# Rounding the key slab before the sigmoid of the gates, with half of its remainder on VectorE, in an eight-core encoder step

## The chip, the cores and the metric

The kernel runs on the 8 cores of one Trainium2 chip (two dies of four cores). Every core executes the same program on its own part of the frames. The metric is the device time in microseconds (us) of the slowest core; smaller is better.

## What is computed

One inference step of a one-layer encoder trunk, for a prompt of 1024 frames and 8 running streams of 16 frames. All branches start from one projection of the normalised input; here it is cut to what matters:

```
h = _rmsnorm(x, norm_attn)
hq, hf, hi, hg, dq, dk, dv, mq, gl = _split_in(h @ w_in)
...
fg = lb + (1.0 - lb) * jax.nn.sigmoid(f.astype(jnp.float32))   # gates of the recurrence
logf = jnp.log(fg)
k = 1.0 - fg
...
w = p[:, :, 0] - lam * p[:, :, 1]                               # differential attention
```

`dq`, `dk`, `dv` are queries, keys and values of 8 attention heads, `hi` and `hf` the values and forget gates of a recurrence (HGRN2). After these come a merge of three branches and a feed-forward network with a short convolution.

## The kernel before

Every product with a weight is made in three terms on TensorE (PE). The weight is fetched in slabs of 128x2048 numbers. ScalarE (ACT) rounds a slab to a high part (`weight_hi`, `round_w`, L273), another engine subtracts that from the slab and so makes the remainder, the low part (`weight_lo`, `rest`, L279, written over the slab itself), and PE multiplies high by high, high by low and low by high. PE waits for a slab's low part in `w_parts` (semaphore `w_lo`). In the part of the program that matters here, all of a remainder is made by GpSimd (POOL, `rest_w`, 128x2048). Slabs from number `LATE` on are split: one half is made by POOL, the other by VectorE (DVE, `rest_w_dve`, 128x1024 each), and PE then waits for a second semaphore, `w_lo_dve`, too. Both halves wait only for the rounding.

There are two buffers for high parts here and three for slabs, used in turn. A rounding therefore waits until PE is done with the slab before the last one, and for the slab's own transfer.

The stage of the change is `window_phase`. It goes over four pairs of heads, p = 0 to 3. For each pair five slabs are used in this order: `DQ` (queries), `DK` (keys), `DV` (values), then `HI` and `HF_PAST` (values and forget gates of the recurrence; exchanged in the last pair). `slab(p, n)` is slab number 5p+n. The engines each run their own hand-written order, and all wait for each other by semaphores:

- PE ends a pair with the four products of the forget gates F0 to F3, the group's output, and the two query tiles of the next pair (`query_tile(p + 1, h)`, 48 matmuls of 256 columns). Then come the six key products K00 to K12 of the next pair (`product_k`, 24 matmuls of 346 or 348 columns each, L307 to L309), the decays of the previous pair, and the value rows.
- ACT copies F3 out of its bank (`forget`, L611), applies the sigmoid to the gates (`sigmoid`, L684, 128x1792) and only then rounds the key slab (`g.round_w(act, slab(p, 1))` at the head of the next pair's turn of the loop). Then it copies the query (L621, L623) and the key products (L611) out of their banks; after the third of these comes the logarithm of the gates (`log`, L688).
- POOL makes the remainder of the key slab first thing in a pair (`g.rest_w(pool, slab(p, 1))`), then the bias of the pair's first head (`own_bias`, L966).
- DVE begins a pair with `window_state(p - 1)`, which starts with `gates` (L805, L807, L809: the lower bound is applied to the sigmoid, and the keys 1 - f are made), followed by work that waits for the logarithm. Then it copies the value rows out.

A "change from one pair to the next" below is the stretch from F3 of pair p to K00 of pair p+1. There are three of them.

Of the kernel before, what the change touches and what calls it, by code (L numbers as in the profile page):

```python
# [21 lines left out]
P = 128  # L22
# [34 lines left out]
def slab_names():  # L57

    s = []
    for p in range(PAIRS):  # L60
        s += [(n, p) for n in ("DQ", "DK", "DV") + (("HI", "HF_PAST") if p < PAIRS - 1 else ("HF_PAST", "HI"))]
    s += [(n, j) for n in ("HF", "HQ", "MQ", "MK", "MV", "HG") for j in range(4)]
    for n in BRANCHES:
        for j in range(4):
            s += [("GL", n, j), ("WB", n, j)]
    s += [("WO", j) for j in range(4)] + [("UP", j) for j in range(FT)]
    s += [("DOWN", j, half) for j, half in DOWN_ORDER]
    return s
# [5 lines left out]
SLABS = slab_names()  # L74
SLAB_AT = {n: i for i, n in enumerate(SLABS)}

LATE = SLAB_AT["HF", 1]
# [3 lines left out]
def slab_width(n):  # L81
    return DOWN_K * P if SLABS[n][0] == "DOWN" else SLAB


def dve_share(n):
    return 0 if n < LATE else slab_width(n) // 2 // P * P


def flat(ap):
    return ap.rearrange("p a n -> p (a n)")  # L90
# [65 lines left out]
class Program:  # L156
# [129 lines left out]
            self.rested = n + 1  # L286

    def rest_w_dve(self, dve, until):
        for n in range(max(self.rested_dve, LATE), min(until, len(SLABS) - 1) + 1):
            self.rest(dve, n, slice(0, dve_share(n))).then_inc(self.w_lo_dve, 1)  # L290
            self.rested_dve = n + 1

    def w_parts(self, pe, name, n=SW, kt=KT):
        at = SLAB_AT[name]
        pe.wait_ge(self.w_lo, at + 1)
        if at >= LATE:
            pe.wait_ge(self.w_lo_dve, at + 1 - LATE)
        return [t[:, 0:kt * n].rearrange("p (k n) -> p k n", n=n)
                for t in (self.high[self.high_at[at][0]], self.low[self.stage_at[at][0]])]

# [214 lines left out]
def window_phase(g):  # L515
# [75 lines left out]
    def slab(p, n):  # L591
        return 5 * p + n

    with nc.Block() as block:
# [13 lines left out]
        def _(act):  # L608
            def evac(n, dst, cols, **kw):
                ps = R.ready(act, n)  # L610
                R.freed(act.activation(dst, ps[:, 0:cols], ACT.Copy, **kw), n)  # L611

            def query(p):

                n = f"Q.{p}"
                ps = R.ready(act, n)
                wide = ps.rearrange("p (h n) -> p h n", n=QW)[:, :, 0:LOC]
                for m in range(2):
                    half = slice(m * DH, (m + 1) * DH)
                    for s, a, w in ((0, OWN + DEC_S, HALO), (2, OWN, DEC_S)):  # L620
                        act.activation(qb[half, s:s + 2, m * DEC_S:m * DEC_S + w], wide[half, :, a:a + w], ACT.Copy,  # L621
                                       scale=DH ** -0.5)
                R.freed(act.activation(q[:], wide, ACT.Copy, scale=DH ** -0.5), n)  # L623

            def key(p, h, c):
                a, w = CHUNKS[c]
                if p:
                    act.wait_ge(sc_full, 3 * p)
                    act.wait_ge(k_out, 16 * p)
                evac(f"K{h}{c}.{p}", kt[:, h, a:a + w], w)  # L630

            def exp_own(p, h):
                u = 3 * p + h
                act.wait_ge(nm_r, u + 1)
                if u:
                    R.wait_full(act, f"WT01.{p}" if h else f"GT2.{p - 1}")
                for m in range(2):
                    ins = act.activation(pb[:, m, 0:SEQ], score[:, m, :], ACT.Exp, bias=nm[:, u % 2, m:m + 1],
                                         accum_out=sm[:, u % 2, m:m + 1])
                ins.then_inc(sc_free, 1)  # L640
# [34 lines left out]
            def forget(p, j):  # L675
                if j == 0 and p:
                    R.wait_full(act, f"S.{p - 1}")
                ts = PAST_PAIRS[j]
                evac(f"F{j}.{p}", flat(lf[:, ts[0]:ts[0] + len(ts), :]), len(ts) * SW)

            def sigmoid(p):
                for j in range(4):
                    R.wait_freed(act, f"F{j}.{p}")
                act.activation(lf[:], lf[:], ACT.Sigmoid).then_inc(sig_r, 1)  # L684

            def log(p):
                act.wait_ge(gate_r, 3 * p + 3)
                act.activation(lf[:], lf[:], ACT.Ln).then_inc(lf_r, 1)  # L688

            def decay(p, j):  # L690

                act.wait_ge(later_r, 5 * p + (1, 3, 5, 5)[j])
                n = f"R{j}.{p}"
                ps = R.ready(act, n)
                for k, t in enumerate(DECAYS[j]):
                    ins = act.activation(lf[:, t, :], ps[:, k * SW:(k + 1) * SW], ACT.Exp)
                R.freed(ins, n)

            def state(p):
                n = f"S.{p}"  # L700
                ps = R.ready(act, n)
                if p:
                    act.wait_ge(base_out, 16 * p)
                ins = act.activation(flat(base[:]), ps[:, 0:SW], ACT.Copy)
                R.freed(ins, n)
                R.wait_freed(act, n)
                act.dma_start(g.s["base_state"][:, 2 * p:2 * p + 2, :], base[:]).then_inc(base_out, 16)

            act.wait_ge(zeroed, 1)
            for p in range(PAIRS):  # L710
                g.round_w(act, slab(p, 1))
                if p:
                    act.wait_ge(sc_full, 3 * p)
                query(p)
                if p == 0:
                    act.wait_ge(lam_r, 1)
                    act.activation(lsum[:], lsum[:], ACT.Exp).then_inc(lexp_r, 1)
                for c in range(3):
                    key(p, 0, c)
                if p:  # L720
                    log(p - 1)
                g.round_w(act, slab(p, 2))
                for c in range(3):
                    key(p, 1, c)
                R.wait_freed(act, f"K00.{p}")
                R.wait_freed(act, f"K10.{p}")
                act.dma_start(g.o["dk"][p], kt[:, :, 0:OWN + DEC_S]).then_inc(k_out, 16)
                if p:
                    for j in range(4):
                        decay(p - 1, j)  # L730
                g.round_w(act, slab(p, 3))
                if p:
                    state(p - 1)
                exp_own(p, 0)
                if p == LAST:
                    forget(p, 0)
                    forget(p, 1)
                g.round_w(act, slab(p, 4))
                turned(p, 0, 0)
                if p == LAST:  # L740
                    forget(p, 2)
                turned(p, 0, 1)
                exp_own(p, 1)
                if p == LAST:
                    forget(p, 3)
                    sigmoid(p)
                else:
                    forget(p, 0)
                turned(p, 1, 0)
                turned(p, 1, 1)  # L750
                exp_group(p)
                g.round_w(act, slab(p, 5))
                if p < LAST:
                    forget(p, 1)
                for j in range(3):
                    group_turned(p, j)
                if p < LAST:
                    forget(p, 2)
                    group_out(p)
                    forget(p, 3)  # L760
                    sigmoid(p)
                else:
                    group_out(p)
# [6 lines left out]
        def _(dve):  # L770
# [107 lines left out]
            def window_state(p):  # L878
                gates(p)
                later_sums(p, 0, 5)  # L880
                for j in range(4):
                    decayed(p, j)
# [21 lines left out]

            for p in range(PAIRS):
                if p:
                    window_state(p - 1)
                for j in range(5):
                    rows_out(p, "V", j)
                if p == LAST:  # L910
                    last_pair(p)
                    break
                own_max(p, 0)
                rows_out(p, "I", 0)
                join(p, 0)
                rows_out(p, "I", 1)
                own_max(p, 1)
                rows_out(p, "I", 2)
                join(p, 1)
                rows_out(p, "I", 3)  # L920
                own_out(p, 0)
                group_max(p)
                rows_out(p, "I", 4)
                group_weights(p)
                own_out(p, 1)
                group_out(p)
# [1437 lines left out]
```

## Time and profile before

| what | us |
|---|---|
| median of three runs (1107.79 to 1115.48) | 1112.75 |
| the profiled execution | 1115.28 |
| its span, on the slowest core (core 1) | 1113.1 |
| spans of the eight cores | 1098.2 to 1113.1 |
| PE busy | 984.5 (88%) |
| DVE busy | 579.1 (52%) |
| ACT busy | 442.0 (40%) |
| POOL busy | 466.9 (42%) |

Times within the trace are microseconds from the span's start. A busy engine in the table is one whose instructions cover the time, not one at its peak: matmuls overlap, and TensorE's clock has a granted share in the profile's rows, where 1.00 is the level of 2.4 GHz and 0.50 that of 1.2 GHz. The span is shorter than the execution by what lies around it (2.2 us). An idle time in brackets behind an instruction stands before it, with what ended it.

### The profile page before, as it was taken

How to read it: one execution, taken by the hardware profiler on the slowest of the kernel's cores; microseconds unless marked ns; L12 is line 12 of the kernel's file. 1: busy time of each engine (PE TensorE's matmuls, PEld its weight loads, DVE VectorE, ACT ScalarE, POOL GpSimd, SP SyncE). 2: the span in 40 equal slices, each digit the busy share in tenths (PEclk: the TensorE clock that was granted, in tenths of full speed). 3: DMA queues.
4: the chain of work that ended last, by engine and by line, in shares of the span. 5: the costliest groups of instructions: out<-in, count | busy, mean ns of one | idle time of the engine just before them, and what ended most of it. 6: DMA issues, size and time to landing. Idle time of an engine off the chain costs nothing. (4 is left out here: it accounts for less than half of the span.)

```text
span 1113.1 us, 17829 instructions; the slowest of 8 cores (1098.2 to 1113.1 us)
## 1 busy us (share of the span) xinstructions
PE 984.5 (88%) x7522; PEld 934.4 (84%) x7522; DVE 579.1 (52%) x692; ACT 442.0 (40%) x577; POOL 466.9 (42%) x313
## 2 busy tenths in 40 slices
PE   5079998999989999899986968999999886988896
PEld 2079998999989999899976868998999886988796
DVE  5700523116132351314434898650469697799986
ACT  6411122402224114222425843431666455555544
POOL 0428313242225121421203667631377664566663
PEclk9999998999999999999997979896999898999989
DMA  8534122210222102131108715341577574566563
GB/s 262 104 108 138 50 82 81 81 49 18 83 81 92 54 8 113 39 91 49 39 11 272 266 60 190 116 151 74 190 247 256 200 264 152 195 225 225 175 201 109
DMA packets 31556, 144.73 MB, mean 130 GB/s; under 512 B 6080, under 2 KB 12224, under 8 KB 17654
## 3 DMA queue, kind: packets, MB, share of 16 engines
q1 hardware_dynamic: 25782, 130.53, 35.1%
q0 software_dynamic: 4032, 11.96, 3.7%
q8 instruction: 60, 0.98, 0.3%
q10 hardware_dynamic: 1664, 1.11, 0.3%
q14 instruction: 18, 0.15, 0.1%
HBM read 134.67 MB, written 8.91 MB: 129 GB/s over the span
## 5 line engine op out<-in xcount | busy, mean ns | idle before, releaser
L279 POOL TENSOR_TENSOR weight_lo<-weight_stage,weight_hi 128x1024 fp32r<-128x1024 f32 (+2 forms) x65 | 220.8, 3397 | 313.6 <-ACT weight_hi L273 313.6
L343 PE MATMUL banks<-weight_hi,h_hi 128*128 128x256 f32 x800 | 228.6, 286 | 0.0
L345 PE MATMUL banks<-weight_hi,h_lo 128*128 128x256 f32 x800 | 224.7, 281 | 0.0
L344 PE MATMUL banks<-weight_lo,h_hi 128*128 128x256 f32 x800 | 223.6, 279 | 0.0
L343 PEld LDWEIGHTS banks<-weight_hi,h_hi 128*128 128x128 f32 x800 | 150.4, 188 | 1.5 <-issue 0.8
L344 PEld LDWEIGHTS banks<-weight_lo,h_hi 128*128 128x128 f32 x800 | 151.3, 189 | 0.1
L345 PEld LDWEIGHTS banks<-weight_hi,h_lo 128*128 128x128 f32 x800 | 150.6, 188 | 0.0
L273 ACT ACTIVATE weight_hi<-weight_stage 128x2048 fp32r<-128x2048 f32 (+1 forms) x65 | 119.8, 1844 | 39.1 <-DMA weight_stage<-in_weights 18.9
L307 PE MATMUL banks<-h_hi,weight_hi 128*128 128x348 f32 (+2 forms) x256 | 84.0, 328 | 45.3 <-PEq L382 33.2
L325 PE MATMUL banks<-own_h_parts,weight_hi 128*128 128x292 f32 x266 | 81.1, 383 | 19.5 <-POOL weight_lo L279 8.3
L307 PEld LDWEIGHTS banks<-h_hi,weight_hi 128*128 128x128 f32 x256 | 51.5, 201 | 46.9 <-issue 34.2
L279 DVE TENSOR_TENSOR weight_lo<-weight_stage,weight_hi 128x1024 fp32r<-128x1024 f32 (+1 forms) x44 | 76.7, 1743 | 24.5 <-ACT weight_hi L273 23.7
L279 POOL TENSOR_TENSOR weight_lo<-weight_stage,weight_hi_late 128x1024 fp32r<-128x1024 f32 (+1 forms) x23 | 66.1, 2875 | 42.0 <-ACT weight_hi_late L273 42.0
L308 PE MATMUL banks<-h_lo,weight_hi 128*128 128x348 f32 (+2 forms) x256 | 83.3, 325 | 0.0
L309 PE MATMUL banks<-h_hi,weight_lo 128*128 128x348 f32 (+2 forms) x256 | 82.9, 324 | 0.0
L325 PEld LDWEIGHTS banks<-own_h_parts,weight_hi 128*128 128x128 f32 x266 | 58.5, 220 | 21.9 <-POOL weight_lo L279 8.8
L796 DVE COPY value_rows<-banks 128x512 f32<-128x512 f32 (+1 forms) x20 | 12.8, 639 | 108.2 <-PE banks L345 108.2
L326 PE MATMUL banks<-own_h_parts,weight_lo 128*128 128x146 f32 x252 | 62.4, 248 | 0.0
L326 PE MATMUL banks<-h_parts,weight_lo 128*128 128x148 f32 x238 | 55.9, 235 | 0.0
L325 PE MATMUL banks<-h_parts,weight_hi 128*128 128x296 f32 x196 | 50.6, 339 | 5.9 <-issue 5.9
L326 PEld LDWEIGHTS banks<-own_h_parts,weight_lo 128*128 128x128 f32 x252 | 55.0, 218 | 0.0
L279 POOL TENSOR_TENSOR weight_lo_late<-weight_stage_late,weight_hi 128x1024 fp32r<-128x1024 f32 (+1 forms) x15 | 39.4, 2627 | 36.9 <-ACT weight_hi L273 36.9
(390 smaller groups left out, 2471.7 us busy)
## 6 DMA issues: line engine op xcount, KB each, us to landing
weight_stage<-in_weights SPq DMA_DIRECT2D x76, 1024.0 KB, 5.2
weight_stage_late<-in_weights SPq DMA_DIRECT2D x18, 1024.0 KB, 5.3
weight_stage<-in_weights SPq DMA_DIRECT2D x12, 704.0 KB, 4.8
x_t<-in_x_t SPq DMA_DIRECT2D x8, 521.0 KB, 11.1
cached_k_t<-in_cache_k_t POOLq DMA_DIRECT2D x4, 1024.0 KB, 7.4
cached_v<-in_cache_v POOLq DMA_DIRECT2D x4, 1024.0 KB, 8.3
weight_stage_late<-in_weights SPq DMA_DIRECT2D x4, 704.0 KB, 5.2
scratch_bias_row<-bias_rows SPq DMA_DIRECT2D x1, 1536.0 KB, 11.2
```

The lines of the kernel that those rows point to most:

```text
L273: act.activation(self.high[high][:, 0:w], self.stage[slot][:, 0:w], ACT.Copy).then_inc(self.w_hi, 1)
L279: return eng.tensor_tensor(self.low[slot][:, part], self.stage[slot][:, part], self.high[high][:, part].bitcast(F32), ALU.subtract)
L307: pe.matmul(out, wh[:, k, c], xh[:, xk + k, cols], start=(first and k == ks[0]), stop=False)
L308: pe.matmul(out, wh[:, k, c], xl[:, xk + k, cols], start=False, stop=False)
L309: ins = pe.matmul(out, wl[:, k, c], xh[:, xk + k, cols], start=False, stop=(last and k == ks[-1]))
L325: pe.matmul(out, wh[:, k, c], both, start=(k == first), stop=False)
L326: ins = pe.matmul(out[:, 0:width], wl[:, k, c], high, start=False, stop=False)
L343: pe.matmul(out, xh[:, k, rows], wh[:, k, :], start=(k == 0), stop=False)
L344: pe.matmul(out, xh[:, k, rows], wl[:, k, :], start=False, stop=False)
L345: ins = pe.matmul(out, xl[:, k, rows], wh[:, k, :], start=False, stop=(k == KT - 1))
L796: R.freed(dve.tensor_copy(flat(dst[:, ts[0]:ts[0] + len(ts), :]), ps[:, 0:len(ts) * SW]), n)
```

## The change

```
 def dve_share(n):
-    return 0 if n < LATE else slab_width(n) // 2 // P * P
+    keys = n < LATE and SLABS[n][0] == "DK" and SLABS[n][1]
+    return slab_width(n) // 2 // P * P if n >= LATE or keys else 0
+
+
+def dve_count(n):
+    return sum(dve_share(m) > 0 for m in range(n + 1))
...
     def rest_w_dve(self, dve, until):
-        for n in range(max(self.rested_dve, LATE), min(until, len(SLABS) - 1) + 1):
-            self.rest(dve, n, slice(0, dve_share(n))).then_inc(self.w_lo_dve, 1)
+        for n in range(self.rested_dve, min(until, len(SLABS) - 1) + 1):
+            if dve_share(n):
+                self.rest(dve, n, slice(0, dve_share(n))).then_inc(self.w_lo_dve, 1)
             self.rested_dve = n + 1
...
         pe.wait_ge(self.w_lo, at + 1)
-        if at >= LATE:
-            pe.wait_ge(self.w_lo_dve, at + 1 - LATE)
+        if dve_share(at):
+            pe.wait_ge(self.w_lo_dve, dve_count(at))
...
                     group_out(p)
                     forget(p, 3)
+                    g.round_w(act, slab(p + 1, 1))
                     sigmoid(p)
...
             for p in range(PAIRS):
                 if p:
+                    g.rest_w_dve(dve, slab(p, 1))
                     window_state(p - 1)
```

The key slabs of pairs 1 to 3 (the first pair's number is 0 and leaves it out) are now split between POOL and DVE as the late slabs are. Their rounding stands on ACT behind the copy of F3 and ahead of the sigmoid; the call at the head of the next turn then finds nothing to do. The arithmetic and the number of matmuls and transfers stay the same. Line numbers of the changed kernel are higher by 5 to 8 in this part.

ACT at the change from pair 0 to pair 1, in the kernel before (`group_values` is the last row but one ahead of the sigmoid, `query` the copy of the next pair's query):

```order
L673 ACTIVATE group_values<-banks 128x128
L611 ACTIVATE log_forget<-banks 128x256
L684 ACT_TABLE_LOAD
L684 ACTIVATE log_forget<-log_forget 128x1792
L273 ACTIVATE weight_hi<-weight_stage 128x2048
L621 ACTIVATE query_blocks<-banks 64x2x2
```

and the same place in the changed kernel:

```order
L679 ACTIVATE group_values<-banks 128x128
L617 ACTIVATE log_forget<-banks 128x256
L278 ACTIVATE weight_hi<-weight_stage 128x2048
L690 ACT_TABLE_LOAD
L690 ACTIVATE log_forget<-log_forget 128x1792
L627 ACTIVATE query_blocks<-banks 64x2x2
```

The rounding has moved up past the sigmoid and the load of its function table; nothing else moved.

DVE at the same place, before (`diff_out` from 128x2x18 is the last work of pair 0, the rows of `log_forget` and `hgrn_keys` are `gates`):

```order
L871 COPY diff_out<-banks 128x128
L876 COPY diff_out<-banks 128x2x18
L805 TENSOR_TENSOR log_forget<-log_forget,lower_bound_pair 128x1792
L807 TENSOR_TENSOR log_forget<-log_forget,lower_bound_pair 128x1792
L809 TENSOR_SCALAR hgrn_keys<-log_forget 128x1792
```

and in the changed kernel:

```order
L878 COPY diff_out<-banks 128x128
L883 COPY diff_out<-banks 128x2x18
L284 TENSOR_TENSOR weight_lo<-weight_stage,weight_hi 128x1024
L812 TENSOR_TENSOR log_forget<-log_forget,lower_bound_pair 128x1792
L814 TENSOR_TENSOR log_forget<-log_forget,lower_bound_pair 128x1792
L816 TENSOR_SCALAR hgrn_keys<-log_forget 128x1792
```

DVE has one instruction more, ahead of `gates`. On POOL the second of two remainders of 128x2048 in a row becomes one of 128x1024; the first (the slab `DQ`) stays whole. PE and the queue of SyncE (SP), which issues the slabs' transfers, have the same rows as before.

## Rows read from the trace of the kernel before

**Rows 1.** Waits of PE, core 1, 60 to 600 us: total, times, longest.

```profile
PE banks L307 <- POOL weight_lo L279: 12.1, 3, 4.0
...
PE banks L1147 <- DVE hgrn_keys L832: 1.5, 1, 1.5
```

**Rows 2.** Timeline of PE, first change: start, duration, instruction [idle before].

```profile
184.68 0.29 PE L308 MATMUL banks<-h_lo,weight_hi 128*128 128x256 f32 x1
184.80 0.28 PE L309 MATMUL banks<-h_hi,weight_lo 128*128 128x256 f32 x1
189.12 0.66 PE L307 MATMUL banks<-h_hi,weight_hi 128*128 128x348 f32 x1 [4.04 <-POOL weight_lo L279]
```

**Rows 3.** Stretches after the wait: length, PE, PEld, DVE, ACT, POOL busy, PEclk, DMA.

```profile
189.10:191.00 1.90, 1.88 (x6) 1.88 (x7) 1.87 (x2) 0.00 (x0) 1.90 (x1) 0.50 0.05 22
...
194.00:195.00 1.00, 1.00 (x9) 1.00 (x7) 0.00 (x0) 0.00 (x0) 0.00 (x0) 1.00 0.00 0
```

**Rows 4.** Timeline of ACT at the first change.

```profile
179.17 0.39 ACT L611 ACTIVATE log_forget<-banks 128x256 f32<-128x256 f32 x1 [2.76 <-PE banks L345]
179.65 1.28 ACT L684 ACT_TABLE_LOAD   x1
180.94 1.70 ACT L684 ACTIVATE log_forget<-log_forget 128x1792 f32<-128x1792 f32 x1
182.55 1.90 ACT L273 ACTIVATE weight_hi<-weight_stage 128x2048 fp32r<-128x2048 f32 x1
185.17 0.52 ACT L621 ACTIVATE query_blocks<-banks 64x4 f32<-64x4 f32 x4 [0.72 <-PE banks L309]
...
195.44 0.46 ACT L611 ACTIVATE key_t<-banks 128x348 f32<-128x348 f32 x1 [9.33 <-PE banks L309]
199.28 0.46 ACT L611 ACTIVATE key_t<-banks 128x348 f32<-128x348 f32 x1 [3.38 <-PE banks L309]
...
203.58 1.28 ACT L688 ACT_TABLE_LOAD   x1
```

**Rows 5.** Timeline of ACT at the second and at the third change.

```profile
315.82 0.52 ACT L621 ACTIVATE query_blocks<-banks 64x4 f32<-64x4 f32 x4 [0.72 <-PE banks L309]
...
325.51 0.46 ACT L611 ACTIVATE key_t<-banks 128x348 f32<-128x348 f32 x1 [8.75 <-PE banks L309]
...
445.89 0.52 ACT L621 ACTIVATE query_blocks<-banks 64x4 f32<-64x4 f32 x4 [0.72 <-PE banks L309]
...
455.57 0.46 ACT L611 ACTIVATE key_t<-banks 128x348 f32<-128x348 f32 x1 [8.75 <-PE banks L309]
```

**Rows 6.** Timelines of DVE and of POOL at the first change.

```profile
184.74 6.21 DVE L807 TENSOR_TENSOR log_forget<-log_forget,lower_bound_pair 128x1792 f32<-128x1792 f32 x1
190.98 1.51 DVE L809 TENSOR_SCALAR hgrn_keys<-log_forget 128x1792 f32<-128x1792 f32 x1
...
184.53 4.54 POOL L279 TENSOR_TENSOR weight_lo<-weight_stage,weight_hi 128x2048 fp32r<-128x2048 f32 x1 [16.45 <-ACT weight_hi L273]
```

**Rows 7.** Timelines of DVE and of POOL in a later stage, split remainders.

```profile
598.90 3.44 DVE L279 TENSOR_TENSOR weight_lo_late<-weight_stage_late,weight_hi 128x1024 fp32r<-128x1024 f32 x1 [7.99 <-ACT weight_hi L273]
...
607.86 1.22 DVE L279 TENSOR_TENSOR weight_lo<-weight_stage,weight_hi 128x1024 fp32r<-128x1024 f32 x1 [2.95 <-ACT weight_hi L273]
...
607.90 3.38 POOL L279 TENSOR_TENSOR weight_lo<-weight_stage,weight_hi 128x1024 fp32r<-128x1024 f32 x1 [6.65 <-ACT weight_hi L273]
```

**Rows 8.** The key slab's transfer for pair 1: its issue, and issue to landing.

```profile
153.28 0.33 SPq L262 DMA_DIRECT2D weight_stage<-in_weights  x1
...
DMA to landing us min/median/max: 6.5/6.5/6.5
```

**Rows 9.** Longer stretches of core 1, columns as in rows 3.

```profile
100.00:180.00 80.00, 80.00 (x726) 76.33 (x725) 24.64 (x32) 16.76 (x26) 24.75 (x23) 1.00 0.24 77
...
576.00:579.00 3.00, 1.47 (x11) 1.09 (x11) 1.88 (x4) 0.82 (x3) 0.00 (x0) 1.00 0.00 0
...
706.00:724.00 18.00, 18.00 (x140) 17.76 (x140) 12.04 (x9) 5.63 (x5) 11.03 (x5) 0.84 0.45 132
```

## The prediction, made before the changed kernel was run

> **What bounds the kernel now.** I began with the page's shares of busy time: TensorE (PE) works 88% of the span and every other engine about half of it or less. So the question is where PE stands still or runs slowly. The second view was the waits of PE. In the stage of the change they hold one entry that concerns it: the first key product (L307) waits three times for the remainder made by POOL, 12.1 us in all [rows 1], once at each change from one pair of heads to the next. In PE's timeline the last matmul of the query starts at 184.80 and the first of K00 only at 189.12 [rows 2].
>
> The third view was the stretches with the granted clock, because a wait can cost more than its length. The clock is at full level (2.4 GHz) while PE is busy without a break, as in 100 to 180 us [rows 9]. After the idle 4.04 us it is at half level (1.2 GHz) from 189.1 to 191, and at full level again by 194 [rows 3]. So K00 is slow as well as late. I price both at once with ACT's copies out of the banks, each of which starts when PE has finished a product. From the query's copy to the copy of K00 it takes 195.44 - 185.17 = 10.27 us; the next copy, K01, comes after 199.28 - 195.44 = 3.84 us [rows 4]. K00 has the same 24 matmuls as K01, and without a wait and at full clock it would take 3.84 us too. The first change thus loses 10.27 - 3.84 = 6.43 us. The second loses 325.51 - 315.82 - 3.84 = 5.85, the third 455.57 - 445.89 - 3.84 = 5.84 [rows 5]. **Sum: 18.1 us**, of which 12.1 is waiting and 6.0 the slow clock after it (and the restart).
>
> What ends last there? ACT's order is copy of F3 at 179.17, table load, sigmoid to 182.64, rounding 182.55 to 184.45 [rows 4]; POOL's remainder runs from 184.53 to 189.07 [rows 6], and PE starts 0.05 later. The chain is ACT, then POOL, then PE. Nothing in it waits for a transfer.
>
> **The change, step by step.** *The rounding moves up.* It follows the copy of F3, which ends at 179.56. Before, neighbours on ACT overlap by about 0.1 us (182.64 against 182.55), so it starts at 179.48 to 179.56 and ends 1.90 later, at about 181.4: 3.1 us earlier than 184.45. May it start there? It needs the high buffer that PE has used for the gates, whose last product is F3; the copy of F3 waits for that same product, so this costs nothing. It also needs its own slab: issued at 153.28, landed 6.5 later at 159.8 [rows 8], 19.7 us before it is wanted. No transfer is moved by this, since SP's transfers are released by PE's products and not by ACT.
>
> *The remainder is split.* Two halves of 128x1024 take the place of one 128x2048 of 4.54 us [rows 6]. This kernel has the pair of halves later on. There DVE starts at 607.86 and takes 1.22; POOL starts at 607.90 and shows 3.38, so that both are done 3.42 after the first started [rows 7]. The other order costs as much: a DVE half that comes second shows 3.44 [rows 7]. These rows say that the two do not run side by side: 3.4 is one after the other, 1.2 and some 2.2. L807 shows it in the stage itself, where it takes 6.21 us while POOL's remainder runs [rows 6]. So the halves are worth 4.54 - 3.42 = 1.12 us, and not half of 4.54, which would be 2.27.
>
> The Trainium skill, "SBUF — State Buffer", section "SBUF: two separate sides", says that VectorE operations with two SBUF inputs and GpSimd's share one port pair that is locked for a whole instruction. By that rule the split buys only what VectorE is faster, as the rows say; by a view in which the two share nothing, the remainder would be ready about a microsecond earlier.
>
> *When the key slab is ready.* 181.4 + 0.05 + 3.42 = 184.85 to 184.95. PE issues the query's matmuls every 0.12 us (184.68, 184.80) [rows 2], so the first of K00 could go at 184.92. These meet within 0.1 us. I take no wait, and for the bounds 0 below and 0.5 us above at each change. The path is 3.1 + 1.1 = 4.2 us shorter, and the wait from 184.92 to 189.12 is 4.2: both parts of the change are needed for all of it.
>
> *Is the clock kept?* If PE stands for 0.1 us or less, the stretch before it was full and the clock should stay full. A nearby row bounds a larger remainder of the wait: PE's wait of 1.5 us for L832 [rows 1] lies in 576 to 579, where the granted clock is 1.00 throughout [rows 9]. The bound on the other side is the 4.04 us that did bring half clock. What is left of the wait, at most 1 us even if a step slips, is nearer to the first. So I take the full 6.0 us for the clock.
>
> *What is pushed back.* The sigmoid with its table load comes behind the rounding: 181.4 + 1.28 + 1.70, about 184.5 in place of 182.64. The query's copy wants ACT at 185.17, so ACT is free in time. DVE's `gates` start at 184.5 to 184.9, when POOL's half lets go. L807, alone, needs about 6.21 less the POOL remainder's 4.3 of overlap, so 2 us; L805 the same; L809 1.5 [rows 6]; with POOL's short bias instruction between them they end by 191.5, while before they ended at 190.98 + 1.51 = 192.49. The logarithm asks for them with its table load at 203.58 [rows 4], now 6.4 earlier, at 197.2: 5.7 us of cover are left. If that cover went, ACT would stop at the logarithm, behind which the rounding of the value slab and the copy of K10 are queued. DVE's own half costs 1.2 us in 3.2 us in which DVE only waited for the sigmoid; behind it in its queue is only `gates`. PE's second wait (`w_lo_dve`) ends within the 3.42 already counted. The other slabs, the logarithm and the decays are released by PE's key products or the copies of these, so they move forward with them, and the 18.1 us should reach the end.
>
> **Sum.** 3 x 4.04 for the waits and 6.0 for the clock, 18.1 in all, less 0 to 1.5 for what is left of a wait. The profiled execution took 1115.28 (span 1113.1), which gives 1097.2 (span 1095.0). It lies 2.5 above the median of the runs, 1112.75; from there the time is 1094.7, and I say **1095**.
>
> **Rivals.**
> *A wait is left, the clock holds.* If the halves were no faster than the whole (4.54 in place of 3.42), the slab would be ready 1.1 us late three times: 14.8 saved, 1098. For it: the two ends meet with nothing to spare. Against it: rows 7, in both orders. Chance 0.12.
> *The clock falls all the same*, at this place or some microseconds later, because PE had rested less before: only 12.1 is saved, 1100.6. For it: the fall is the chip's decision and its place within a stretch is not fixed by the program. Against it: 80 us of busy PE with 1.00 throughout [rows 9]. Chance 0.08.
> *The change does not bring its effect.* The rounding, next in ACT's order, would wait for its transfer, or `gates` would be late for the logarithm, and PE would stand there in place of here: 1107 to 1113. Against it stand 19.7 us of slack for the transfer and 5.7 for `gates`. Chance 0.05.
> *Slower: the clock is lowered in the middle of dense work.* In 706 to 724 PE is busy all the time, yet the mean granted clock is 0.84, which costs 0.16 x 18 = 2.9 us [rows 9]. A PE that no longer pauses between pairs could meet this in the window stage. To end 1% above before, it has to eat 18.1 + 11.1 = 29.2 us, that is 29.2 / 0.16 = 183 us at this clock; from 113 us on the gain is gone. Against it: in this stage PE already runs 80 us at a time without a break and keeps 1.00. Chance 0.03.
>
> The Trainium skill, "TensorE: Matmul & The Clock Gate", section "Seeing it yourself", describes a current limit that takes a die to 13/16 of the clock when three of its cores run dense matmuls, for as long as they do. By that rule this rival would be the normal case; the row of 100 to 180 us disagrees with it for this stage.
>
> **How the numbers follow.** My forecast has 0.72, the rivals 0.12, 0.08, 0.05 and 0.03. The runs before spread from 1107.79 to 1115.48, about 4 us to each side of the median, which the forecast takes over: 1091 to 1099. With the first two rivals and two more microseconds below, for a fall of the clock elsewhere that may be missed, the range is 1089 to 1101. A measurement of this kernel can tell about 1% (11.1 us) from no change. Faster by more than that (below 1101.6) are the forecast and the first two rivals, less a little for scatter: 0.91. Within 1%: 0.06. Slower: 0.03.
>
> **What would show it.** Right: PE's waits no longer hold POOL's remainder at the key products, or with under 0.3 us each; the time from the query's copy to that of K00 is 3.8 to 4.2 us; the granted clock is 1.00 around all three changes; the rounding starts 0.1 us or less after the copy of F3; DVE's and POOL's halves add to 3.4; the logarithm follows the third key copy at once. Wrong would be a pair of halves above 4 us, a half clock after K00 begins, or a new wait of PE of over a microsecond between 185 and 583 us.

## The result, and the profile after

| what | before, us | after, us |
|---|---|---|
| ratio of the times, with its 95% interval | 1 | 0.9854 (0.9814 to 0.9894) |
| the same at the median before (1113.07 in four runs) | 1113.07 | 1096.8 |
| the profiled execution | 1115.28 | 1095.66 |
| its spans by core | 1098.2 to 1113.1 | 1081.3 to 1093.9 |
| mean of the eight spans | 1104.3 | 1088.7 |

The changed kernel is 1.5% faster. Of its four executions two (1095.66 and 1096.78) enter the ratio; in the others (1135.25 and 1145.41) one die ran at a lower clock than the other, as it also did in some executions of the kernel before beside the later experiments (up to 1202.06), and such executions are left out everywhere below.

The views below are of core 6, the slowest core of the changed kernel. First the waits of PE from 60 to 560 us (total, times, longest), against [rows 1]:

```profile
PE banks L313 <- PEq L388: 35.2, 1, 35.2
PE banks L313 <- DMA rows_after<-in_rows_after: 1.2, 1, 1.2
```

L313 is L307 of the kernel before. The first row is the start of the stage, which the kernel before has too; the second ends at 72.1 us, ahead of the first change, and two cores of the kernel before show it as well (0.8 and 0.3 us). The three waits for POOL's remainder are no longer there. PE's timeline where the query ends and K00 begins, against [rows 2]:

```profile
186.75 0.29 PE L314 MATMUL banks<-h_lo,weight_hi 128*128 128x256 f32 x1
186.88 0.28 PE L315 MATMUL banks<-h_hi,weight_lo 128*128 128x256 f32 x1
187.02 0.42 PE L313 MATMUL banks<-h_hi,weight_hi 128*128 128x348 f32 x1
187.28 0.32 PE L314 MATMUL banks<-h_lo,weight_hi 128*128 128x348 f32 x1
```

K00 follows the query after 0.14 us, and its second matmul takes 0.32 us; the first of K00 took 0.66 before and 0.42 now. The granted clock, against [rows 3] (length, then PE, PEld, DVE, ACT and POOL busy, PEclk, DMA share, GB/s):

```profile
100.00:187.00 87.00, 87.00 (x784) 83.29 (x783) 27.07 (x35) 21.78 (x28) 28.22 (x25) 1.00 0.32 88
187.00:200.00 13.00, 13.00 (x83) 12.98 (x82) 5.39 (x3) 2.94 (x9) 3.01 (x2) 1.00 0.27 92
```

It is 1.00 right through the change of pairs, and so it is on all eight cores from 100 to 560 us. ACT, against [rows 4]:

```profile
181.25 0.38 ACT L617 ACTIVATE log_forget<-banks 128x256 f32<-128x256 f32 x1 [2.76 <-PE banks L351]
181.53 1.91 ACT L278 ACTIVATE weight_hi<-weight_stage 128x2048 fp32r<-128x2048 f32 x1
183.45 1.28 ACT L690 ACT_TABLE_LOAD   x1
184.75 1.71 ACT L690 ACTIVATE log_forget<-log_forget 128x1792 f32<-128x1792 f32 x1
187.25 0.52 ACT L627 ACTIVATE query_blocks<-banks 64x4 f32<-64x4 f32 x4 [0.80 <-PE banks L315]
...
191.23 0.46 ACT L617 ACTIVATE key_t<-banks 128x348 f32<-128x348 f32 x1 [3.03 <-PE banks L315]
195.06 0.46 ACT L617 ACTIVATE key_t<-banks 128x348 f32<-128x348 f32 x1 [3.37 <-PE banks L315]
...
199.36 1.28 ACT L694 ACT_TABLE_LOAD   x1
```

The rounding stands directly behind the copy of F3 and the sigmoid behind it. From the query's copy to that of K00 it is 3.98 us in place of 10.27. DVE and POOL at the same place, against [rows 6]:

```profile
183.47 1.23 DVE L284 TENSOR_TENSOR weight_lo<-weight_stage,weight_hi 128x1024 fp32r<-128x1024 f32 x1 [1.88 <-ACT weight_hi L278]
186.48 2.37 DVE L812 TENSOR_TENSOR log_forget<-log_forget,lower_bound_pair 128x1792 f32<-128x1792 f32 x1 [1.79 <-ACT log_forget L690]
188.88 2.44 DVE L814 TENSOR_TENSOR log_forget<-log_forget,lower_bound_pair 128x1792 f32<-128x1792 f32 x1
191.36 1.09 DVE L816 TENSOR_SCALAR hgrn_keys<-log_forget 128x1792 f32<-128x1792 f32 x1
...
183.51 3.45 POOL L284 TENSOR_TENSOR weight_lo<-weight_stage,weight_hi 128x1024 fp32r<-128x1024 f32 x1 [13.35 <-ACT weight_hi L278]
```

The halves are done 3.49 us after DVE started, and the gates end at 192.45, 6.9 us before the table load of the logarithm.

For comparing kernels I use one stretch: from ACT's copy of F3 to its copy of K00. Both wait for PE alone, so a busier ACT in between does not shift them. Without any wait and at full clock it is 6.0 (F3 to the query's copy, [rows 4]) + 3.84 = 9.84 us. Eight cores with three changes each give 24 values:

| kernel | wait of PE, us | the stretch, us | mean sum of three |
|---|---|---|---|
| before | 4.04 | 15.45 to 16.95 | 47.6 |
| after | under 0.1 | 9.97 to 10.00 | 30.0 |

The window stage is 17.6 us shorter. A longer stretch says the same: from the first change's copy of F3 to ACT's first row behind the window stage (`mixed<-diff_out`, L1345 before, L1353 after) it is 404.9 us before and 387.3 after, on the mean of the eight cores. The mean of the spans fell by 15.6 and the slowest core's by 19.2: on the mean of the cores, what comes ahead of that stretch was 1.1 us longer and what comes behind it 0.8 in these two executions, and the cores differ among themselves by some microseconds.

### The profile page after: what moved, and what is told of

Same layout as the page of the kernel before. It is cut to its first block and busy times, and to the rows that moved or that the text cites. A ratio compares the mean times of both kernels' runs of the same rounds, so it can differ in the third digit from the quotient of the medians.

```text
span 1093.9 us, 17832 instructions; the slowest of 8 cores (1081.3 to 1093.9 us)
## 1 busy us (share of the span) xinstructions
PE 970.4 (89%) x7522; PEld 921.5 (84%) x7522; DVE 573.3 (52%) x695; ACT 441.8 (40%) x577; POOL 462.3 (42%) x313
## 5 line engine op out<-in xcount | busy, mean ns | idle before, releaser
L284 POOL TENSOR_TENSOR weight_lo<-weight_stage,weight_hi 128x1024 fp32r<-128x1024 f32 (+2 forms) x65 | 216.0, 3324 | 301.5 <-ACT weight_hi L278 301.4
L313 PE MATMUL banks<-h_hi,weight_hi 128*128 128x348 f32 (+2 forms) x256 | 81.2, 317 | 36.4 <-PEq L388 35.2
L284 DVE TENSOR_TENSOR weight_lo<-weight_stage,weight_hi 128x1024 fp32r<-128x1024 f32 (+1 forms) x47 | 84.5, 1799 | 24.1 <-ACT weight_hi L278 23.2
L313 PEld LDWEIGHTS banks<-h_hi,weight_hi 128*128 128x128 f32 x256 | 49.1, 192 | 37.8 <-issue 36.2
L314 PE MATMUL banks<-h_lo,weight_hi 128*128 128x348 f32 (+2 forms) x256 | 80.6, 315 | 0.0
L315 PE MATMUL banks<-h_hi,weight_lo 128*128 128x348 f32 (+2 forms) x256 | 80.3, 314 | 0.0
## 6 DMA issues: line engine op xcount, KB each, us to landing
x_t<-in_x_t SPq DMA_DIRECT2D x8, 521.0 KB, 11.2
```

The costliest lines, as they stand in the source:

```text
L284: return eng.tensor_tensor(self.low[slot][:, part], self.stage[slot][:, part], self.high[high][:, part].bitcast(F32), ALU.subtract)
L313: pe.matmul(out, wh[:, k, c], xh[:, xk + k, cols], start=(first and k == ks[0]), stop=False)
L314: pe.matmul(out, wh[:, k, c], xl[:, xk + k, cols], start=False, stop=False)
L315: ins = pe.matmul(out, wl[:, k, c], xh[:, xk + k, cols], start=False, stop=(last and k == ks[-1]))
```

## The experiments

**One part of the change alone.** Is it the earlier rounding, the second engine, or only both? The rounding alone, on the kernel before:

```
                     group_out(p)
                     forget(p, 3)
+                    g.round_w(act, slab(p + 1, 1))
                     sigmoid(p)
```

> The kernel before with only the rounding moved ahead of the sigmoid; POOL makes the whole remainder (4.54 us). Theory (chain of ACT, then POOL, then PE): high part ready 1.9 us after the copy of F3, remainder 4.54 later, so PE waits about 1.1 us at each of the three changes. The clock stays full after so short a wait, as after the 1.5 us wait for L832: query copy to K00 copy 3.84 + 1.25 = 5.1 us. Saved 18.1 - 3 x 1.25 = 14.3 us, ratio 0.987. Rival (any idle PE lowers the clock): the wait is 1.1 but K00 is 2 us slow, copy to copy 7 us, saved 8 to 9 us, ratio 0.992. Rival (L805 and L807, now later, collide with POOL and lengthen its remainder): POOL shows over 5 us.

The stretch is 11.11 to 11.14 us in all 24 places, sum 33.4: 14.2 of the 17.6 us are saved. Two executions took 1099.20 us (the profiled one) and 1108.02; for the ratio it was run again:

> Only the rounding moved, once more for an interval, beside the changed kernel. From the traces it saves 47.6 - 33.4 = 14.2 us of the window stage where the changed kernel saves 17.6: ratio 0.987, between 0.983 and 0.991, and 3.4 us (0.3%) above the changed kernel. Rival (the split's second engine matters more than its 1.1 us): 6 us or more above it.

The stretch is again 11.12 to 11.14, and the ratio 0.982 (0.968 to 0.996); the interval is too wide for the 3.4 us, which only the traces show. PE's waits of this kernel (first run), and POOL's remainder beside the displaced first step of the gates on DVE:

```profile
PE banks L307 <- POOL weight_lo L279: 3.0, 3, 1.0
```

```profile
184.87 3.50 DVE L806 TENSOR_TENSOR log_forget<-log_forget,lower_bound_pair 128x1792 f32<-128x1792 f32 x1 [4.89 <-ACT log_forget L684]
...
181.90 4.59 POOL L279 TENSOR_TENSOR weight_lo<-weight_stage,weight_hi 128x2048 fp32r<-128x2048 f32 x1 [13.35 <-ACT weight_hi L273]
```

Three waits of 1.0 us and no slow K00 at any of them. POOL does not get longer (4.59 against 4.54); DVE pays for the collision, as L806 shows 3.50 us where one alone takes 2.02.

The halves alone, that is the changed kernel without the line above:

```
                     group_out(p)
                     forget(p, 3)
-                    g.round_w(act, slab(p + 1, 1))
                     sigmoid(p)
```

> The changed kernel with the rounding back behind the sigmoid; the halves stay on VectorE and POOL. Theory (the halves run one after the other, 3.42 us in all): high part ready at the same time as before, remainder 1.1 us earlier, PE waits 2.9 to 3.0 us at each change in place of 4.04. What the clock does after 3 us is not shown by any row so far: if it falls as after 4.04, 3.4 us are saved (ratio 0.997), if it holds, 9.4 us (0.9915). Rival (halves side by side): ready 2.3 us earlier, wait 1.8 us. DVE now makes its half ahead of the first step of the gates, which so far ran in front of the remainder: gates end about 1 us later or earlier, without effect.

PE waits 2.9 us three times:

```profile
PE banks L313 <- POOL weight_lo L284: 8.7, 3, 2.9
```

So the halves bring 1.1 us and not 2.3: one after the other, as I held. The stretch takes two values, 13.0 in 9 places and 14.5 in 14, and once 15.75, sum 42.0: 5.5 us saved, and a ratio of 0.9962 (0.9925 to 0.9999). The clock fell at 15 of 24 waits, and stayed at 1.00 behind the other 9, a mixture that neither of the two expected cases names. The two values in one kernel, second change, cores 0 and 7, each from 300 to 330 us:

```profile
300.00:330.00 30.00, 27.12 (x226) 26.52 (x215) 9.03 (x5) 10.38 (x16) 6.42 (x3) 0.94 0.22 76
...
300.00:330.00 30.00, 27.11 (x246) 26.38 (x245) 9.04 (x5) 8.06 (x14) 6.43 (x3) 1.00 0.22 76
```

The PE is busy for the same time, but at 0.94 of the clock on core 0 and 1.00 on core 7. Nor does the half clock always begin with the product. The second change on core 1, where K00 starts at 316.61:

```profile
316.60:317.60 1.00, 0.99 (x6) 0.99 (x7) 1.00 (x1) 0.00 (x0) 1.00 (x1) 1.00 1.07 451
318.60:320.60 2.00, 2.00 (x9) 2.00 (x8) 2.00 (x1) 0.00 (x0) 0.99 (x2) 0.50 0.06 14
```

In 8 of the 15 slow places the first microsecond of K00 is at 1.00 like this, and the half clock (0.50) follows behind it. The parts together save 17.6 where the two alone save 14.2 + 5.5 = 19.7: whichever comes first already takes most of the clock's loss away.

**Putting the wait back.** In the changed kernel each key slab of pairs 1 to 3 is rounded two or three times in a row (the second kernel has 2 where the diff has 1), with nothing else altered:

```
             if before is not None:
                 act.wait_ge(self.full, self.slab_used[before])
+            for _ in range(1 if n < LATE and dve_share(n) else 0):
+                self.act.done(act, act.activation(self.high[high][:, 0:w], self.stage[slot][:, 0:w], ACT.Copy))
```

> The changed kernel with each key slab of pairs 1 to 3 rounded twice in a row, so the high part is ready 2.0 us later and everything else stands where it is in the changed kernel. Theory: wait of PE 2.0 to 2.2 us at each change and nothing else but the clock. Clock held: query copy to K00 copy 6.0 us. Clock fallen: 8 us or a little less. In sum over the changed kernel 6.3 us, or up to 12. The sigmoid ends 2 us later too and may delay the query copy by 1.3 us, which PE would not notice.

PE waits 1.8 us, and the stretch is 11.88 to 12.20 in 19 places and 13.4 to 13.7 in 5, sum 36.9. (Seven of the 19, all at the second change, lie 0.3 us above the rest at full clock; no run explains this.) It is 7.0 us above the changed kernel, of which 3 x 1.95 = 5.9 is the later high part. My "query copy to K00 copy" does not serve here, since ACT is late with the query's copy; the stretch from F3 does. This one execution took 1118.11, some 14 us more than the stretch explains (1096.8 + 7.0). The slowest cores lost it in a later stage: on cores 0 and 1 (spans 1112.2 and 1116.3) the granted clock was 0.81 and 0.80 for 68 us while PE worked densely, and 0.2 x 68 is 13.6; on core 2 (1098.2) it was 1.00. From 654 to 722 us, core 1 first, then core 2:

```profile
654.00:722.00 68.00, 67.93 (x529) 66.91 (x528) 45.06 (x35) 25.40 (x27) 42.72 (x15) 0.80 0.48 155
```

```profile
654.00:722.00 68.00, 64.27 (x576) 62.83 (x575) 50.20 (x36) 26.63 (x28) 44.04 (x16) 1.00 0.49 171
```

> As before with the slab rounded three times in a row, high part 4.0 us later than in the changed kernel: the wait of the kernel before is put back by other means. Theory (18 us are the wait of 4 us and the clock after it, three times, and nothing else of the new order counts): PE waits 4.0 to 4.2 us, query copy to K00 copy 9.7 to 10.3 us, time within 2 us of the kernel before, ratio 0.998 to 1.002. Rival (the gain comes in part from the new order of the rest, for instance gates that no longer collide with POOL): time stays 3 us or more below the kernel before although the wait is back.

PE waits 3.7 us, a third of a microsecond less than before the change (the high part is 3.9 later than in the changed kernel, not 4.2), and the stretch is 15.2 to 16.5 in 23 places and 13.8 in one, sum 46.1. Ratio 0.9998 (0.9957 to 1.0038): with the wait back the gain is gone, although ACT, POOL and DVE still run in the new order. The interval, some 4 us to each side, is too wide to exclude the rival's 3 us; the traces do it. The sum of the stretches is 1.5 us below that of the kernel before (47.6), and the longer stretch, from the first F3 to behind the window stage, is 1.5 below it too (403.4 against 404.9): the new order brings nothing there of its own.

The five lengths of the wait, in order (a slow K00 is one in which the granted clock falls to 0.50):

| wait of PE, us | kernel | slow K00 in 24 places |
|---|---|---|
| 1.0 | rounding alone (both runs) | 0 and 0 |
| 1.8 | rounded twice | 5 |
| 2.9 | halves alone | 15 |
| 3.7 | rounded three times | 23 |
| 4.04 | before | 24 |

The 24 places of a row come from one execution each (two for the first row). Against a place with the same wait and full clock, a slow K00 costs 1.5 us in most cases and up to 2.7. A wait has a price at full clock too: with the rounding alone the stretch is 11.12, which is the 9.84, the wait of 1.0 and 0.28 more.

**The order of the halves.** If the two engines wait for each other, the slower one's half is the dear one, and VectorE alone should be sooner than both:

```
-    return slab_width(n) // 2 // P * P if n >= LATE or keys else 0
+    return SLAB if keys else slab_width(n) // 2 // P * P if n >= LATE else 0
```

(with POOL's part and PE's count of it left out for these slabs)

> The changed kernel with the whole remainder of the key slabs of pairs 1 to 3 on VectorE (128x2048) and none on POOL. Theory (halves on the two engines run one after the other, so the slower engine's half is the dear one): DVE needs about 2 x 1.1 + 0.15 = 2.35 us, the remainder is ready 1.1 us earlier than with two halves (3.5 after the high part), the rest of 0.14 us that is left of PE's wait goes: copy of F3 to copy of K00 9.84 us in place of 9.98, sum 0.4 us, not measurable in the time; ratio to before 0.983 to 0.987. Rival (the engines work side by side and the 3.4 us of POOL's half have another cause): one engine with twice the work is ready later than two halves would be, 2 x 1.22 against 1.22 and what POOL needs alone.

```profile
184.62 2.29 DVE L284 TENSOR_TENSOR weight_lo<-weight_stage,weight_hi 128x2048 fp32r<-128x2048 f32 x1 [1.88 <-ACT weight_hi L278]
187.64 2.02 DVE L813 TENSOR_TENSOR log_forget<-log_forget,lower_bound_pair 128x1792 f32<-128x1792 f32 x1 [0.72 <-ACT log_forget L691]
...
188.15 0.32 PE L314 MATMUL banks<-h_hi,weight_hi 128*128 128x348 f32 x1
188.31 0.32 PE L315 MATMUL banks<-h_lo,weight_hi 128*128 128x348 f32 x1
```

One engine with all the work needs 2.29 us, two with half each 3.49. The last two rows are PE's, the first ones of K00. The stretch is 9.86 or 9.87 in every one of the 24 places, K00's first matmul takes 0.32 us and not 0.42, and the first step of the gates is back at 2.02. The time, 0.9791 (0.969 to 0.990), cannot be told from that of the changed kernel beside it:

> The changed kernel itself, on the same chip and beside the same runs of the kernel before as its variants. Ratio 0.982 to 0.989; copy of F3 to copy of K00 9.98 us.

That kernel gave 0.9797 (0.968 to 0.991), stretch 9.98 to 10.00.

**The same idea for the late slabs.** The late slabs are split in halves as well, 89 of them (my expectation counted only those of full width, and these a little short).

```
-    return slab_width(n) // 2 // P * P if n >= LATE or keys else 0
+    return slab_width(n) * 3 // 4 // P * P if n >= LATE or keys else 0
```

> The changed kernel with three quarters of every split remainder on VectorE in place of half, in the late stages too (71 slabs there). Theory: a remainder is ready some 0.4 us earlier after its rounding (3.0 in place of 3.4), but DVE gets 0.5 us more work in each of some 70 slabs, 35 us in all, in stages where its busy share is 0.9 at the end; so the last stage gets longer: ratio to before 0.99 to 1.02, slower than the changed kernel by 5 to 30 us. Rival (PE's waits of 11 us for POOL's remainders in the later stages are what counts): 3 to 8 us faster than the changed kernel.

Here I was wrong, and by a lot: median 1075.55 us, ratio 0.9617 (0.953 to 0.970), 22 us below the changed kernel beside it (1097.75), or 19 by the mean of the spans over the four executions of each. The costliest groups by form show why VectorE's cost, as I had summed it, did not come; first the changed kernel in that repeat, then three quarters (busy, mean ns, idle before):

```profile
L284 DVE TENSOR_TENSOR weight_lo<-weight_stage,weight_hi 128x1024 fp32r<-128x1024 f32 x39 | 73.0, 1872 | 23.6 <-ACT weight_hi L278 23.4
```

```profile
L284 DVE TENSOR_TENSOR weight_lo<-weight_stage,weight_hi 128x1536 fp32r<-128x1536 f32 x39 | 77.9, 1998 | 30.0 <-ACT weight_hi L278 29.7
```

DVE's half showed 1872 ns where one alone takes about 1.22 us [rows 7]: read so, a third of it was waiting for POOL. Three quarters alone take 1.76 us (the key slab of the first change in this kernel), so with 1998 ns the waiting is down from 0.65 to 0.24. I had charged DVE 0.5 us more a slab; it got 0.13, because the waiting shrank as the work grew. From 800 to 1000 us (core 3 of the repeat, core 5 of three quarters):

```profile
800.00:1000.00 200.00, 176.45 (x1337) 172.89 (x1336) 167.19 (x221) 115.25 (x137) 127.67 (x93) 0.94 0.63 222
```

```profile
800.00:1000.00 200.00, 185.43 (x1439) 182.07 (x1438) 164.20 (x258) 123.91 (x151) 111.25 (x117) 0.97 0.69 235
```

In the same 200 us PE starts 1439 matmuls in place of 1337 and DVE is busy no longer than before. How the shorter remainder turns into some 20 us is less clear. PE's waits from 570 us on fell from 56.6 to 41.9 us on the mean of the cores, but those put down to POOL's remainder only from 10.0 to 7.7 (my rival priced these at 3 to 8 us); the largest part, 15.2 to 5.6, is time before which the profile names no releaser. Four more kernels look for the best share and split the gain (with all on VectorE, POOL's empty part is left out):

> Three quarters once more, beside its two neighbours: 1070 to 1080 us, ratio to before 0.958 to 0.972.

> As before with seven eighths on VectorE: between three quarters and all. Theory: within 4 us of both. Rival (a best share in between): faster than both by over 4 us.

> Every remainder that was split, in the window stage and later, made by VectorE alone. Three quarters on DVE were 21 us faster than half, against my expectation: DVE's halves of 1024 showed 1872 ns on average where one alone takes 1.22, so they had waited for POOL, and those of 1536 show only 1998. Theory (what counts is that neither waits for the other): the whole on DVE takes 2.3 us, DVE gains no waiting and POOL's own small work no longer stands in front of a remainder; another 3 to 10 us, 1066 to 1073. Rival (DVE becomes the bound where its busy share is 0.9): in the up-projection a step grows by 0.3 to 0.6 us, the time is 1080 to 1095.

> The kernel before with only the share of the late slabs raised to three quarters; the changes between pairs stand as they were. If the gains are independent, as the two stages follow each other, it is 17.6 us slower than three quarters with the change: 1090 to 1096 us, ratio 0.977 to 0.985. Rival (part of the 21 us came from the window stage or from a chance of this chip): 1100 us or more.

| kernel | median, us | ratio to before | mean of the spans |
|---|---|---|---|
| changed kernel, repeat | 1097.75 | 0.9797 (0.968 to 0.991) | 1089.1 |
| three quarters | 1075.55 | 0.9617 (0.953 to 0.970) | 1067.8 |
| three quarters, repeat | 1079.74 | 0.9691 (0.965 to 0.973) | 1069.2 |
| seven eighths | 1080.06 | 0.9699 (0.966 to 0.974) | 1073.8 |
| all on VectorE | 1084.84 and 1085.78 (two executions) | none | 1076.9 |
| before, late slabs at three quarters | 1090.75 | 0.9805 (0.977 to 0.985) | 1084.5 |

The mean of the spans in the table is that of the profiled execution. "Neither waits for the other" is thus not the whole story, since all on VectorE came out slower than three quarters: 1076.1 and 1076.9 on the mean of the spans in its two executions, against 1067.2 to 1070.4 in the eight of three quarters. Its remainder is 2342 ns, while three quarters had 1939 in the repeat:

```profile
L284 DVE TENSOR_TENSOR weight_lo<-weight_stage,weight_hi 128x2048 fp32r<-128x2048 f32 x39 | 91.3, 2342 | 32.7 <-ACT weight_hi L278 32.6
```

```profile
L284 DVE TENSOR_TENSOR weight_lo<-weight_stage,weight_hi 128x1536 fp32r<-128x1536 f32 x39 | 75.6, 1939 | 30.9 <-ACT weight_hi L278 30.7
```

The rival that DVE then sets the pace fits, as both times lie in its 1080 to 1095 us, but no run isolates it. Three quarters and seven eighths cannot be told apart by the intervals of their ratios; the mean of the spans does tell them apart, with 1071.8 to 1073.8 in the four executions of seven eighths, all above the eight of three quarters. The gains of the two stages nearly add: 1084.5 - 1069.2 = 15.3 us between the last row and three quarters in the same comparison, against 17.6 plus the 0.4 of the changes. The window stage has its share of this in full (17.5 us); behind it the last row is 3.4 us shorter, where the two profiled executions of three quarters differ by 1.8 themselves. Three quarters for all is the fastest kernel I ran.

## Why the prediction came out as it did

**The place and the sum.** I said 1095 (1089 to 1101) and the ratio gives 1096.8. The loss of 18.1 us that I read on core 1 is the mean of the eight cores too (47.6 - 3 x 9.84); 17.6 of it was won and 0.4 is left. Putting the wait back by other means brought the time back to 0.9998 of before. Without the view of the clock the forecast would have been 1100.6. The time alone does not decide this, as its interval runs from 1092.4 to 1101.3 and holds that figure and the first rival's 1098 as well; the stretches decide it, with 17.6 us and not 12.1. The 6.0 us that I called the slow clock and the restart are 0.8 of restart (three times 0.28, which the rounding alone shows at full clock) and 5.2 of clock.

**The rounding moves up.** It began 0.28 us after the copy of F3 began and ended 2.19 after it (183.44), where I had 2.2. Alone it brought 14.2 us. The 14.8 of my first rival, for a remainder still made whole, counted only the 1.1 us of a wait and not the restart behind it (three times 0.28).

**The halves.** 3.49 us from the first start to the last end, as against 3.42; worth 1.1 us, as the wait of 2.9 with the halves alone shows. One engine at 2.29 us beats both, which shows that they do not run side by side. The Trainium skill, "SBUF — State Buffer", section "SBUF: two separate sides", has a VectorE instruction with two SBUF inputs and a GpSimd instruction that reads SBUF take one port pair in turn, each for its whole length; these rows agree with it.

**When the slab is ready.** Here the step missed slightly. I took no wait; the stretch was 9.98 and not 9.86 as with VectorE alone, so 0.12 us were left at each change, 0.4 in all. The slab itself was ready when I had said, 5.71 us after the copy of F3 began (186.96 - 181.25; I had 5.68 to 5.78). K00 started 5.77 us after it, where VectorE alone has 5.75; the other 0.10 is in its first matmul, with 0.42 us and the second one 0.26 behind it (0.32 and 0.16 with VectorE alone). It lies within the 0 to 0.5 that I had kept for it.

**The clock.** It stayed at 1.00 in the window stage of the changed kernel. My bound from the nearest row (1.5 us without a fall) held for the 1.0 us of the rounding alone, but it had little to spare: at 1.8 us the clock already fell in 5 places of 24. One row with a wait and no fall shows that a fall can stay away, not that it does.

**What is pushed back.** The gates ended 11.2 us after the copy of F3, I had 12.3; the cover ahead of the logarithm was 6.9 us and I had 5.7. Nothing new waits in PE's list between the first change and the end of the window stage.

**The slower rival.** A clock lowered in dense work did not come in the window stage. That it can cost what I said is shown by the kernel rounded twice, with 0.80 over 68 us in a later stage, in one execution. The Trainium skill, "TensorE: Matmul & The Clock Gate", section "Seeing it yourself", has a die held at 13/16 as long as three cores work densely; by that rule the window stage should have run at 0.81. The rows say 1.00, on all eight cores.

## What to carry to other kernels

Price a wait of TensorE by the time from one product's end to the next, not by its length alone: here 6.0 of the 18.1 us came after the wait, nearly all of it as a product partly at half clock. When an engine's order holds something that nobody is waiting for (the sigmoid) ahead of something that the busiest engine waits for (the rounding), try exchanging them and price the cover of the first one's next user; here it had 6.9 us, and the exchange cost nothing that a stretch shows. And before work is halved between VectorE and GpSimd, compare the duration of a half with that of the same instruction alone: if it is longer, half may be the wrong share, and more on the faster engine may cost it little. All of it is not always best either: for the key slabs alone it was as good as any, for all the late slabs three quarters were some 7 us better.

## What the runs showed that I had not expected

A wait does not lower the clock from a fixed length on. Between 1.0 and 4.04 us the number of slow restarts grows from 0 to 24 in 24, and cores of one execution differ at the same wait (0.94 and 1.00 at 2.9 us). And VectorE's work on the late remainders could grow by half (1024 to 1536 columns) while its busy time per instruction rose by 7% (1872 to 1998 ns), against 44% for the same two instructions alone (1.22 to 1.76 us): the time that VectorE stands waiting for GpSimd is part of what the profile counts as busy.
